# Swapping the halves of q and k for the rotation by transfers within SBUF instead of a product

**Profile.** The page is one execution under the profiler, slowest core; times in us unless marked ns, Lnnn a source line. Parts: engine busy times, 40 slices in busy tenths (PEclk is TensorE's granted clock), DMA queues, the critical chain, the costliest instruction groups (busy, mean ns, idle before and its releaser), DMA issues.

```text
span 5471.1 us, 66745 instructions
## 1 busy us (share of the span) xinstructions
PE 5174.2 (95%) x25699; PEld 4413.0 (81%) x25699; DVE 2616.4 (48%) x4368; ACT 1436.4 (26%) x2029; POOL 2926.4 (53%) x1124
## 2 busy tenths in 40 slices
PE   2999999999989999999899999999999899999997
PEld 1677887777777777787678888888888799999997
DVE  6222204545555553466677656663000057666764
ACT  1111101233322232101132233333222233333332
POOL 1566576434444444666534433344444488888873
PEclk6999999999999999999999999999999999999999
DMA  8222223111111111766433343444333478898983
GB/s 325 70 77 77 77 92 123 54 58 61 61 59 53 61 61 62 250 240 237 161 127 111 114 138 133 150 148 153 119 121 120 134 278 312 316 318 316 316 317 142
DMA packets 245058, 840.16 MB, mean 154 GB/s; under 512 B 24080, under 2 KB 89744, under 8 KB 200624
## 3 DMA queue, kind: packets, MB, share of 16 engines
q1 hardware_dynamic: 127632, 562.09, 29.7%
q10 hardware_dynamic: 94752, 141.98, 7.5%
q0 software_dynamic: 22528, 134.30, 6.4%
HBM read 766.91 MB, written 71.37 MB: 153 GB/s over the span
## 4 chain that ended last, share of the span: by engine, by line
PE 81%; DVE 7%; issue 6%; ACT 2%; DMA 2%; POOL 1%; ACTq 0%; SPq 0%; DVEq 0%; POOLq 0%
PE bank L848 9%; PE bank L850 9%; PE bank L852 9%; PE bank L540 9%; PE bank L544 8%; PE bank L542 8%; PE bank L945 6%; PE bank L947 6%; PE bank L946 6%; PE bank L911 2%; PE wide L759 1%; DMA raw<-stream 1%; PE wide L748 1%; PE wide L756 1%; DVE dn_cv L1733 1%
## 5 line engine op out<-in xcount | busy, mean ns | idle before, releaser
L482 POOL TENSOR_TENSOR lo<-raw,hi 128x1024 fp32r<-128x1024 f32 x528 | 1278.3, 2422 | 1147.4 <-ACT hi L1271 1143.8
L466 POOL TENSOR_TENSOR hi<-raw,ones 128x2048 fp32r<-128x2048 f32 x168 | 608.6, 3623 | 1271.1 <-PE bank L544 1126.5
L540 PE MATMUL bank<-xh,hi 128*128 128x512 f32 x2624 | 1106.5, 422 | 28.8 <-DVE xl L1512 11.5
L544 PE MATMUL bank<-xh,lo 128*128 128x512 f32 x2624 | 1038.2, 396 | 0.0
L542 PE MATMUL bank<-xl,hi 128*128 128x512 f32 x2624 | 1036.9, 395 | 0.0
L1271 ACT ACTIVATE hi<-raw 128x1024 fp32r<-128x1024 f32 x528 | 547.1, 1056 | 1220.1 <-PE bank L852 1043.5
L848 PE MATMUL bank<-xh,hi 128*128 128x512 f32 x2176 | 859.0, 395 | 8.7 <-DVE xl L1512 8.7
L850 PE MATMUL bank<-xl,hi 128*128 128x512 f32 x2176 | 848.1, 390 | 0.0
L852 PE MATMUL bank<-xh,lo 128*128 128x512 f32 x2176 | 847.9, 390 | 0.0
L469 POOL TENSOR_TENSOR lo<-raw,hi 128x2048 fp32r<-128x2048 f32 x168 | 794.5, 4729 | 13.1
L945 PE MATMUL bank<-CH,hi 128*128 128x384 f32 x2048 | 694.0, 339 | 14.4 <-DVE R L1990 10.2
(11 more groups left out here) (276 smaller groups left out, 5792.3 us busy)
## 6 DMA issues: line engine op xcount, KB each, us to landing
raw<-stream SPq DMA_DIRECT2D x528, 512.0 KB, 3.9
raw<-stream SPq DMA_DIRECT2D x184, 1024.0 KB, 4.8
half<-ada_late SPq DMA_DIRECT2D x128, 512.0 KB, 4.5
act_d<-etile ACTq DMA_DIRECT2D x128, 256.0 KB, 2.0
G_d<-stage ACTq DMA_DIRECT2D x12, 2048.0 KB, 7.5
Gt<-G_d ACTq DMA_DIRECT2D x32, 768.0 KB, 15.2
cf<-act_d ACTq DMA_DIRECT2D x31, 768.0 KB, 17.8
arow<-stream SPq DMA_DIRECT2D x16, 1024.0 KB, 7.3
```

The source lines that it names most:

```text
L466: nc.gpsimd.tensor_tensor(hi[slot][:, :], raw[s][:, :], ones[:, 0:1].to_broadcast([P, D]), ALU.mult).then_inc(hi_done, 1)
L482: nc.gpsimd.tensor_tensor(lo_h[slot], raw_h[h % 4], hi_h[slot].bitcast(F32), ALU.subtract).then_inc(f_lo[h % 4], 1)
L540: nc.tensor.matmul(out, hi[slot][:, w], at_k(xh, k), start=(k == 0), stop=False, skip_group_check=True)
L544: mm = nc.tensor.matmul(out, lo[slot][:, w], at_k(xh, k), start=False, stop=(k == KT - 1), skip_group_check=True)
```

**Old kernel.**

- median of three runs: 5459.97 us (5459.96 to 5466.12)
- profiled execution: 5472.95 us, span 5471.1 us
- TensorE busy: 5174.2 us, 95%
- VectorE, ScalarE, GpSimd busy: 48%, 26%, 53%
- chain that ended last: TensorE 81%, VectorE 7%, issue 6%
- L606, the swap product: 48 matmuls (two for each of 24 swaps), the first at 167.1 us, the last at 618.1 us
- L1545, first step of the rotation: 24, 679 ns each; 190.7 us of VectorE's idle time ended with L606
- L466 and L469, the split of a unit on GpSimd: 3623 and 4729 ns in the mean
- loads of a 1 MB unit: 184, 4.8 us from issue to landing in the median

**Task.**

```python
def partial_rotary(t, positions):
    half = ROPE_DIM // 2            # 16
    ...
    t1, t2 = tf[..., :half], tf[..., half:ROPE_DIM]
    out = jnp.concatenate([t1 * cos - t2 * sin, t2 * cos + t1 * sin, tf[..., ROPE_DIM:]], axis=-1)

attn_qkv = proj[...].reshape(B, S, 3, ATTN_HEADS, HEAD_DIM)     # 12 heads
qa = partial_rotary(attn_qkv[:, :, 0], positions)
ka = partial_rotary(attn_qkv[:, :, 1], positions)
```

**Change tried.** The product with a permutation matrix and the bank that it went to are no longer used. ScalarE, right behind its copy of a q or k tile to SBUF, issues two transfers of 16 x 512 floats from that tile to one of two tiles `swapped`, on its own DMA queue, the first after waiting for the rotation of two tiles before. VectorE waits for both, multiplies in place by the sine, and goes on as before.

```diff
--- before.py
+++ after.py
@@ -195,7 +195,7 @@
         probT = place("probT", [P, 10 * P], F32, r1 + 13 * T * 4)
         yh = place("yh", [P, AH, T], F32R, r1 + 4 * T * 4)
         yl = place("yl", [P, AH, T], F32R, r1 + 8 * T * 4)
-        rtmp = place("rtmp", [32, T], F32, tail + 4 * T * 4)
+        swapped = [place(f"swapped{s}", [32, T], F32, tail + (4 + s) * T * 4) for s in range(2)]
 
         spots = [r2 + n * T * 4 for n in range(16)] + [tail + n * T * 4 for n in range(7)]
         spots += [offset["acst"] + n * T * 4 for n in range(4)]
@@ -300,8 +300,9 @@
         s_turn, s_bycol = sem("s_turn"), sem("s_bycol")
         s_ba, s_rowb, s_rowa, s_row, s_rowd = (sem("s_" + n) for n in ("ba", "rowb", "rowa", "row", "rowd"))
 
-        s_rot, s_rotd, s_vt, s_vtc, s_S, s_nm, s_exp, s_P, s_tr, s_pt, s_pv, s_ya = (
-            sem("a_" + n) for n in ("rot", "rotd", "vt", "vtc", "S", "nm", "exp", "P", "tr", "pt", "pv", "ya"))
+        s_rot = [sem(f"a_rot{s}") for s in range(2)]
+        s_rotd, s_vt, s_vtc, s_S, s_nm, s_exp, s_P, s_tr, s_pt, s_pv, s_ya = (
+            sem("a_" + n) for n in ("rotd", "vt", "vtc", "S", "nm", "exp", "P", "tr", "pt", "pv", "ya"))
         s_yh, s_yl, s_wao, s_waoc, s_gad = (
             sem("a_" + n) for n in ("yh", "yl", "wao", "waoc", "gad"))
 
@@ -595,17 +596,6 @@
             def late_between(at, unit):
                 return (lambda k: sum_late(at[unit]) if k == 8 else None) if unit in at else None
 
-            def swap_halves(h, a):
-
-                n, u = h * 6 + (a // 3) * 2 + a % 3, h * 9 + a
-                pe.wait_ge(bank_free[u % 2], u // 2 + 1)
-                if n >= 1:
-                    pe.wait_ge(s_rotd, n)
-                else:
-                    pe.wait_ge(s_rowb, 1)
-                nc.tensor.matmul(bank[2][0:32, :], acst[0:32, K_PERM:K_PERM + 32],
-                                 qk[h % 2][(a // 3) * 2 + a % 3][0:32, :], start=True, stop=True).then_inc(s_rot, 1)
-
             def turn_v(h, g):
                 u, n = h * 9 + g * 3 + 2, h * 3 + g
                 pe.wait_ge(bank_free[u % 2], u // 2 + 1)
@@ -655,8 +645,6 @@
                 def step(k):
                     if h == 0 and a < 3:
                         rows_between(a, k)
-                    if k == 8 and a >= 1 and (a - 1) % 3 < 2:
-                        swap_halves(h, a - 1)
                     if k == 8 and a >= 1 and (a - 1) % 3 == 2:
                         turn_v(h, (a - 1) // 3)
                     if h >= 1:
@@ -1050,6 +1038,13 @@
                 act.wait_ge(s_pv, 4 * (h + 1))
                 nc.scalar.activation(YA[:, h, :], bank[7][:, :], ACT.Copy).then_inc(s_ya, 1)
 
+            def swap_halves(n, u, x):
+                act.wait_ge(bank_free[u % 2], u // 2 + 1)
+                if n >= 2:
+                    act.wait_ge(s_rotd, n - 1)
+                act.dma_start(swapped[n % 2][0:16, :], x[16:32, :]).then_inc(s_rot[n % 2], 16)
+                act.dma_start(swapped[n % 2][16:32, :], x[0:16, :]).then_inc(s_rot[n % 2], 16)
+
             for h in range(AH):
                 for a in range(9):
                     u = h * 9 + a
@@ -1065,6 +1060,8 @@
                     dst = qk[h % 2][2 * g + j] if j < 2 else vraw[(h * 3 + g) % 2]
                     act.wait_ge(unit_done[u % 2], u // 2 + 1 + ONE)
                     nc.scalar.activation(dst[:, :], bank[u % 2][:, :], ACT.Copy).then_inc(bank_free[u % 2], 1)
+                    if j < 2:
+                        swap_halves(h * 6 + 2 * g + j, u, dst)
                     if u == 0:
                         rows()
                     if u == 2:
@@ -1541,11 +1538,12 @@
                 n, u = h * 6 + (a // 3) * 2 + a % 3, h * 9 + a
                 x = qk[h % 2][(a // 3) * 2 + a % 3][0:32, :]
                 dve.wait_ge(bank_free[u % 2], u // 2 + 1)
-                dve.wait_ge(s_rot, n + 1)
-                step(v.tensor_tensor(rtmp[:, :], bank[2][0:32, :], acst[0:32, K_SIN:K_SIN + T], ALU.mult))
+                other = swapped[n % 2][:, :]
+                dve.wait_ge(s_rot[n % 2], (n // 2 + 1) * 32)
+                step(v.tensor_tensor(other, other, acst[0:32, K_SIN:K_SIN + T], ALU.mult))
                 step(v.tensor_tensor(x, x, acst[0:32, K_COS:K_COS + T], ALU.mult))
                 step.sync()
-                v.tensor_tensor(x, x, rtmp[:, :], ALU.add).then_inc(s_rotd, 1)
+                v.tensor_tensor(x, x, other, ALU.add).then_inc(s_rotd, 1)
 
             def mask_scores(h, i):
                 t = h * 4 + i
```

**Predicted.** TensorE was taken to set the time from 155 to 622 us. 23 swaps at 1.18 us give 27.1 us, the first swap 1.9, together 29.0 us less, or 5431 us; range 5425 to 5438.

**Outcome.** The edit hardly moved the run time (-0.43%).

Seven runs of the kernel after have a median of 5447.6 us (5431.65 to 5451.99); seven of the kernel before, the three of above among them, have 5467.5 us (5459.96 to 5480.56). The ratio is 0.9957 with a 95% interval of [0.9941, 0.9972]: 19.9 us faster by the medians, where 29.0 were forecast. The profiled executions have spans of 5440.8 and 5471.1 us; one kernel's runs differ by up to 20 us, so the account is better taken from marks inside the traces than from two spans.

What follows compares the result with a forecast made beforehand.

Steps and rivals of the forecast that it cites:

- Faster, and by the product's price: TensorE's stream in the attention stage: one swap costs 1.18 us, 23 of them 27.1 us; faster by over 0.2%, chance 0.95.
- The transfers stay hidden: 48 transfers of 32 KB on ScalarE's queue are hidden unless they stop TensorE; loads of 1 MB land in 4.8 us.
- 12 us were to spare: Last rotated half of a head, wanted five k steps into the second unit after it: a transfer may take some 12 us.
- The issue: On ScalarE, mostly idle: issuing two transfers costs about 0.8 us, judged by its two others there, 0.36 and 0.44 us.
- the row stays ready at about 174.1 us: Ahead of the transposes at 176.12 us: VectorE finished their row at about 174.1 us, and nothing makes that earlier.
- a gain of 1.9 us for the first swap: First swap, behind VectorE's row work until 167.15 us: without it TensorE runs sooner into the transposes' wait; about 1.9 us return.

**Why the prediction missed its range.**

The forecast was 5431 us, 29.0 us under 5459.97, with a range of 5425 to 5438. The kernel took 5447.6.

**Faster, and by the product's price: right.** The time falls because 24 permutation products have left TensorE's stream, which ran with hardly a gap from 167 to 622 us (busy for 137.85 of the first 138 us, all of the next 115). The price of one was read from the trace as 1.18 us, by how much it pushes its neighbours apart, and not from its records of 0.59 us, of which it has two. With 23 products left out of the kernel before and nothing put in, the last scores of the attention stage started at 642.4 us instead of 669.5: 27.1 us, 1.18 each.

**The transfers stay hidden: right.** They land in 2.0 us in the median, 3.3 at most, and by the prediction's estimate 12 us were to spare. The Trainium skill, DMA: Bandwidth & Descriptors, § Anatomy of one DMA, puts the fixed cost of a DMA that GpSimd issues at about 2 us, most of it the write's receipt; these come from ScalarE's queue, and their 2.0 us for 32 KB is near it. From the first to the last scores the stage took 385.2 us with the transfers and 385.0 with neither products nor transfers. The issue was put too low: 0.8 us for a pair, 1.1 measured, on an engine that waits anyway. What the estimate left out is that the rotation behind a transfer is now held up by GpSimd: the last one ended at 602.62 us, 9.9 us behind the end of its unit, and TensorE took up the tile at 607.26, so 4.6 us were left.

**That the row stays ready at about 174.1 us: the step that failed.** VectorE computes one row of small values at the start of the stage, and TensorE waits for it before it transposes it. The prediction says that VectorE had finished this row at about 174.1 us and that "nothing in the change makes that earlier"; it asked whether the row could come earlier, not whether it could come later. So it counted a gain of 1.9 us for the first swap, which stood ahead of the transposes, and no loss. In fact the row was ready at 180.75 us, TensorE stood still for 9.0 us, and then ran at a granted clock of 0.50 for 5.8 us. The first swap, with TensorE's wait ahead of it, had delayed the end of the second unit of weights, and with it GpSimd's split of the fourth: it began at 174.90 us before and at 170.57 after, ahead of two row steps of VectorE, which took 2.97 and 4.60 us instead of 0.68 and 0.48. With that split alone held back until the row was ready, and all transfers kept, the steps took 0.68 and 0.48 us again, the transposes started at 174.56 us, and the last scores at 640.5 us, 29.0 us before those of the kernel before, the sum that was forecast (to the tenth by luck: 7.5 us of it came ahead of the first scores, where 7.8 were forecast); the kernel had a median of 5438.9 us against 5466.4 for the kernel before on that chip. So 8.9 us were lost to this collision: 6.2 of wait and about 2.6 of clock. This is the main cause of the miss.

**The transfers have no part in it.** In the kernel before, with its 24 products and none of the new transfers, the first product moved into the next unit, where TensorE does not wait for it, gave the same held steps (2.97 and 4.60 us), transposes at 181.3 us, and a slower kernel (1.0016 [1.0002, 1.0030]). With only TensorE's wait of the first swap put back, without its product, the kernel after took 5444.6 us, against 5447.6 us without that wait and not the 8 us less that were expected: the split began at 171.60 us, still too early, and hit the next operations of the row (scans, 8.90 us instead of 1.36).

**The base: off by 7.5 us.** The forecast started from three runs with a median of 5459.97 us; seven runs of the same kernel have 5467.5. Of the 16.6 us between forecast and result, 7.5 are this. The other 9.1 are about the 8.9 that the row cost, though medians that scatter so cannot confirm it to a few tenths. A range of 5425 to 5438 was narrower than the spread of one kernel, which is 20 us in both. In the one profiled execution of each kernel much of the scatter lies behind the change: from the last scores to the end of the span the profiled executions took 4801.6 us (before), 4791.4 (after), 4796.6 (split held back), 4800.4 (stall put back), 4790.1 (product moved) and 4803.4 (products out), which goes neither with products nor with transfers. Within one kernel the time goes with TensorE's mean granted clock: the two runs of the kernel after at 0.978 took 5431.7 and 5436.9 us, the three at 0.975 took 5447.6 to 5452.0. Why the clock differs from run to run stays open.

**What to carry to other kernels.**

A stall that a change removes is also a delay of everything that waits for the end of that work. Ask of each engine that starts sooner what it will now run beside, above all GpSimd beside VectorE's short operations on SBUF that TensorE waits for. Price a matmul that goes by the distance of its neighbours' starts, and judge gains of half a per cent also by marks at the ends of the changed stage: the medians here moved by 19.9 us and the mark by 20.1, while single spans scatter by 20.

**What the runs showed of the hardware.**

**VectorE is held for the rest of a GpSimd instruction.** A row step of 0.48 us took 4.60 and one of 0.68 took 2.97, each ending 0.3 to 0.5 us after the GpSimd instruction in whose course it began. In the kernels before and after together 42 steps of the rotation with two SBUF inputs began during a split, and all ended 0.53 to 0.56 us behind its record. The wait stands in the profile as duration of the VectorE instruction, not as idle time ahead of it. The Trainium skill, SBUF — State Buffer, § SBUF: two separate sides, calls the port pair that VectorE shares with GpSimd an exclusive lock, kept for the whole instruction, for VectorE operations in a two-port mode or with two SBUF inputs, the latter only against a GpSimd operation that reads SBUF, as the splits do. The traces agree: operations with two SBUF inputs are held, and so is a tensor-scalar on fp32 in SBUF (4.60 us); whether that one ran in a two-port mode no trace shows.

**The source of an operand decides it.** The rotation's first product read PSUM before and took 671 to 679 ns in all 24 cases, though 17 of them began during a split and 11 of these ended before it did. One such case, GpSimd's split and the product within it:

```profile
178.91 4.91 POOL L469 TENSOR_TENSOR lo<-raw,hi 128x2048 fp32r<-128x2048 f32 x1
182.57 0.68 DVE L1545 TENSOR_TENSOR rtmp<-bank,acst 32x512 f32<-32x512 f32 x1 [2.93 <-PE bank L606]
```

It reads SBUF now and is held as well, for up to 4691 ns. Its partner, with two SBUF inputs in both kernels, now starts in 14 of 24 cases just behind the beginning of a split's second instruction, since the swapped rows are there some 3 us behind the end of a unit, and is held for nearly all of it; before, it met at most the end of one. First lines of before, then of after (ns, least/median/most):

```profile
L1545 DVE TENSOR_TENSOR rtmp<-bank,acst x24: 671/679/679, 174.1 to 618.8; 32x512 f32<-32x512 f32 x24
L1546 DVE TENSOR_TENSOR qk<-qk,acst x24: 669/671/1181, 174.7 to 619.4; 32x512 f32<-32x512 f32 x24
```

```profile
L1543 DVE TENSOR_TENSOR swapped<-swapped,acst x24: 671/922/4691, 180.8 to 595.9; 32x512 f32<-32x512 f32 x24
L1544 DVE TENSOR_TENSOR qk<-qk,acst x24: 671/5080/5090, 181.4 to 596.8; 32x512 f32<-32x512 f32 x24
```

A median of 5.08 us instead of 0.67. VectorE's busy time rises from 2616.4 to 2694.0 us, 69.7 of the 77.6 us in these two products. Behind the transposes TensorE waits nowhere in this stage for VectorE, so it costs no time.

**The clock after a wait.** After TensorE stood still for 9.0 us its clock was 0.50 (1.2 GHz) for 5.8 us, with products 0.43 us apart; after 2.66 us it stayed at 1.00, 0.23 apart. The Trainium skill, TensorE: Matmul & The Clock Gate, § What's actually happening, names just these two levels, 1.2 and 2.4 GHz, and the granted clocks of 0.50 and 1.00 agree.

The length of the wait does not settle it alone. In the kernel before a wait of only 1.7 us, then the swap product, was followed by slow products:

```profile
167.10:172.20 5.10, 5.05 (x13) 3.41 (x14) 0.69 (x2) 4.25 (x6) 0.00 (x0) 0.67 0.45 186
```

In the kernel after, with only this wait put back (1.66 us) and no product, it stayed at 1.00 (166.4 to 171.6 us). Whether the product or the moment made the difference stays open.
